# Residual and second norm of a token block in halves and quarters, and a projection product split around the first query

### What is the reference?

```python
y_x = jnp.concatenate([fourier_branch(proj_x, w_fmix), y_x_ssm], axis=-1) @ w_out
x = x + gm_x * rms_norm(y_x, g_post_mix)
hx2 = modulate(rms_norm(x, g_pre_ffn), sf_x, cf_x)      # h * (1 + scale) + shift
...
q = (tb @ w_query).reshape(tbn, PEER_HEADS, PEER_KEY_DIM)
s1 = jnp.einsum('thd,hkd->thk', q[..., :PEER_HALF], sub_keys_1)
s2 = jnp.einsum('thd,hkd->thk', q[..., PEER_HALF:], sub_keys_2)
... # two top 16, top 16 of their sums -> idx, gate
u = expert_u[idx]
v = expert_v[idx]
act = jax.nn.gelu(jnp.einsum('td,thkd->thk', tb, u), approximate=False)
return jnp.einsum('thk,thkd->td', gate * act, v)
```

### What does the change do?

The order of two products is exchanged, and product (1, 1) is taken apart: its first eight weight rows run ahead of the transposes, the ninth between query 0 and its scores, and the last seven after (2, 1). The gate is multiplied into each quarter of the projected row as soon as that quarter is copied; the residual is then added in one operation on each half; the square is taken in halves; the scaling is multiplied before the norm's root is known, and root and shift follow in quarters, each of which frees four transposes. The semaphores' counts follow.

```diff
-OUT_ORDER = [(0, 0), (0, 1), (1, 0), (2, 0), (3, 0), (1, 1), (2, 1), (3, 1)]
-OUT_AHEAD = 6
+OUT_ORDER = [(0, 0), (0, 1), (1, 0), (2, 0), (3, 0), (2, 1), (1, 1), (3, 1)]
+OUT_AHEAD = 5
...
             def x1_norm(t):
-                act.wait_ge(x1_ready, t + 1)
-                A(yrow[t], xrow[t], ACT.Square, accum_out=xsq[:, t:t + 1]).then_inc(ssq_ready, 1)
+                for h in range(2):
+                    act.wait_ge(x1_ready, 2 * t + h + 1)
+                    A(at(80 + 8 * t + 4 * h, HALF), xrow[t][:, h * HALF:(h + 1) * HALF], ACT.Square,
+                      accum_out=xsq[:, 2 * t + h:2 * t + h + 1]).then_inc(ssq_ready, 1)
...
+            def gate_products(t):
+                dve.wait_ge(grow_in, 32)
+                for n in range(4):
+                    dve.wait_ge(wo_evac, OUT_ORDER.index((n, t)) + 1)
+                    y = yrow[t][:, n * NQ:(n + 1) * NQ]
+                    ins = tt(y, y, Grow[0][:, n * NQ:(n + 1) * NQ], ALU.mult)
+                step(ins)
+
             def x1_make(t):
-                dve.wait_ge(wo_evac, OUT_ORDER.index((3, t)) + 1)
...
-                step(stt(yrow[t], yrow[t], r, Grow[0], ALU.mult, ALU.mult))
-                tt(xrow[t], xrow[t], yrow[t], ALU.add).then_inc(x1_ready, 1)
+                for h in range(2):
+                    half = slice(h * HALF, (h + 1) * HALF)
+                    stt(xrow[t][:, half], yrow[t][:, half], r, xrow[t][:, half], ALU.mult, ALU.add).then_inc(x1_ready, 1)
+
+            def scale_half(t, h):
+                half = slice(h * HALF, (h + 1) * HALF)
+                dve.wait_ge(x1_ready, 2 * t + h + 1)
+                dve.wait_ge(grow_in, 48)
+                step(tt(h2row[t][:, half], xrow[t][:, half], Grow[2][:, half], ALU.mult))
...
             def h2_make(t):
...
-                step(stt(h2row[t], xrow[t], q, Grow[2], ALU.mult, ALU.mult))
                 dve.wait_ge(grow_in, 32)
-                tt(h2row[t], h2row[t], Grow[1], ALU.add).then_inc(h2_ready, 1)
-
+                for i in range(4):
+                    part = slice(i * NQ, (i + 1) * NQ)
+                    stt(h2row[t][:, part], h2row[t][:, part], q, Grow[1][:, part], ALU.mult, ALU.add).then_inc(h2_ready, 1)
+
+            gate_products(0)
             x1_make(0)
+            scale_half(0, 0)
             x1_variance(0)
+            scale_half(0, 1)
             h2_make(0)
...
                 if n == X1_AFTER:
+                    gate_products(1)
                     x1_make(1)
+                    scale_half(1, 0)
                 if n == VARIANCE_AFTER:
                     x1_variance(1)
+                    scale_half(1, 1)
...
             def h2_transposes(t):
-                pe.wait_ge(h2_ready, t + 1)
                 pe.wait_ge(wo_evac, len(OUT_ORDER)) if t else pe.wait_ge(rows_evac, 2)
                 for q in range(4):
+                    pe.wait_ge(h2_ready, 4 * t + q + 1)
...
+            w_out(1, 1, FOURIER, stop=False)
             h2_transposes(0)
             query(0)
+            w_out(1, 1, SSM[:1], start=False, stop=False)
             key_scores(0)
-            for n, t in OUT_ORDER[OUT_AHEAD:]:
-                out_product(n, t)
+            out_product(2, 1)
+            w_out(1, 1, SSM[1:], start=False).then_inc(wo_ps, 1)
+            out_product(3, 1)
```

More of the change, by code:

```diff
@@ L259, in build @@
         ysq, yss = small(8), small(2)
-        xsq, fsq, fss = small(2), small(8), small(2)
+        xsq, fsq, fss = small(4), small(8), small(2)
         warm = small(1)
@@ L484, in _ @@
             for t in range(2):
-                sp.wait_ge(x1_ready, t + 1)
+                sp.wait_ge(x1_ready, 2 * t + 2)
                 sp.dma_start(x1_dram[t * P:(t + 1) * P, :], xrow[t]).then_inc(dram_out, 16)
@@ L606, in gather_u @@
                     if n == TOPK:
-                        pool.wait_ge(h2_ready, 2)
+                        pool.wait_ge(h2_ready, 8)
                     before = [m for m in range(n) if EARLY_OF[m] == s]
@@ L869, in x1_norm @@
             def x1_norm(t):
-                act.wait_ge(x1_ready, t + 1)
-                A(yrow[t], xrow[t], ACT.Square, accum_out=xsq[:, t:t + 1]).then_inc(ssq_ready, 1)
+                for h in range(2):
+                    act.wait_ge(x1_ready, 2 * t + h + 1)
+                    A(at(80 + 8 * t + 4 * h, HALF), xrow[t][:, h * HALF:(h + 1) * HALF], ACT.Square,
+                      accum_out=xsq[:, 2 * t + h:2 * t + h + 1]).then_inc(ssq_ready, 1)
                 act.wait_ge(var_ready, ROOT_X + 2 * t + 1)
-                A(xsq[:, t:t + 1], xsq[:, t:t + 1], ACT.Sqrt).then_inc(std_ready, 1)
+                A(xsq[:, 2 * t + 1:2 * t + 2], xsq[:, 2 * t + 1:2 * t + 2], ACT.Sqrt).then_inc(std_ready, 1)
             act.wait_ge(yt_ps, 2)
@@ L894, in scores_out @@
                 if i == 1:
-                    act.wait_ge(x1_ready, 2)
+                    act.wait_ge(x1_ready, 4)
                 if u == PH:
-                    act.wait_ge(h2_ready, 2)
+                    act.wait_ge(h2_ready, 8)
                 A(scores[u // PH][:, u % PH, :] if u else first_scores, PS[:, 6 + i % 2, 0:256], ACT.Copy).then_inc(sc_evac, 1)
@@ L1363, in x1_make @@
                 dve.wait_ge(std_ready, ROOT_Y + 2 * t + 1)
-                dve.wait_ge(grow_in, 32)
                 step(V.reciprocal(r, r))
-                step(stt(yrow[t], yrow[t], r, Grow[0], ALU.mult, ALU.mult))
-                tt(xrow[t], xrow[t], yrow[t], ALU.add).then_inc(x1_ready, 1)
-            def x1_variance(t):
-                dve.wait_ge(ssq_ready, 4 + t + 1)
-                ts(xsq[:, t:t + 1], xsq[:, t:t + 1], 1.0 / D, EPS, ALU.mult, ALU.add).then_inc(var_ready, 1)
+                for h in range(2):
[6 more added lines that the diff above has]
+                step(tt(h2row[t][:, half], xrow[t][:, half], Grow[2][:, half], ALU.mult))
+            def x1_variance(t):
+                a, b = [xsq[:, 2 * t + h:2 * t + h + 1] for h in range(2)]
+                dve.wait_ge(ssq_ready, 4 + 2 * t + 1)
+                step(ts(a, a, 1.0 / D, EPS, ALU.mult, ALU.add))
+                dve.wait_ge(ssq_ready, 4 + 2 * t + 2)
+                ts(b, b, 1.0 / D, a, ALU.mult, ALU.add).then_inc(var_ready, 1)
             def h2_make(t):
-                q = xsq[:, t:t + 1]
+                q = xsq[:, 2 * t + 1:2 * t + 2]
                 dve.wait_ge(std_ready, ROOT_X + 2 * t + 1)
                 step(V.reciprocal(q, q))
-                dve.wait_ge(grow_in, 48)
-                step(stt(h2row[t], xrow[t], q, Grow[2], ALU.mult, ALU.mult))
                 dve.wait_ge(grow_in, 32)
-                tt(h2row[t], h2row[t], Grow[1], ALU.add).then_inc(h2_ready, 1)
+                for i in range(4):
+                    part = slice(i * NQ, (i + 1) * NQ)
+                    stt(h2row[t][:, part], h2row[t][:, part], q, Grow[1][:, part], ALU.mult, ALU.add).then_inc(h2_ready, 1)
+            gate_products(0)
             x1_make(0)
+            scale_half(0, 0)
             x1_variance(0)
+            scale_half(0, 1)
             h2_make(0)
```

### What did one profiled run look like?

The page is one execution under the profiler, slowest core; times in us unless marked ns, Lnnn a source line. Parts: engine busy times, 40 slices in busy tenths (PEclk is TensorE's granted clock), DMA queues, the critical chain, the costliest instruction groups (busy, mean ns, idle before and its releaser), DMA issues.

```text
span 1808.4 us, 13738 instructions
## 1 busy us (share of the span) xinstructions
PE 1472.5 (81%) x4549; PEld 708.0 (39%) x4549; DVE 1307.8 (72%) x1687; ACT 437.1 (24%) x1176; POOL 883.5 (49%) x666
## 2 busy tenths in 40 slices
PE   6999999999998855656555665678999999989963
PEld 3344464556447711111111233345444444433320
DVE  3118888777249989999998989898556566656678
ACT  3011211120112412121122687787100000000010
POOL 0012242312013788887777888775545554522242
PEclk9999999999999976666668899889999999999985
DMA  9998997899649999999999999999999999999997
GB/s 362 387 387 291 334 369 261 324 343 363 230 150 390 386 397 419 418 419 419 419 419 417 417 391 400 408 356 383 415 413 412 412 413 414 417 418 417 417 421 314
DMA packets 166101, 684.77 MB, mean 379 GB/s; under 512 B 16464, under 2 KB 21136, under 8 KB 122768
## 3 DMA queue, kind: packets, MB, share of 16 engines
q0 software_dynamic: 92160, 503.36, 69.4%
q1 hardware_dynamic: 73440, 177.41, 25.9%
q10 hardware_dynamic: 432, 3.15, 0.4%
HBM read 679.56 MB, written 4.29 MB: 378 GB/s over the span
## 4 chain that ended last, share of the span: by engine, by line
DMA 36%; PE 26%; POOL 18%; DVE 10%; issue 5%; SPq 4%; ACT 1%; DVEq 0%; POOLq 0%; ACTq 0%
DMA arena<-in_expert_v,arena 27%; POOL arena L594 18%; PE PS L1754 6%; DMA arena<-in_expert_u,arena 6%; PE PS L1643 6%; PE PS L1919 4%; SPq L404 3%; DMA arena<-in_w_mod 3%; PE PS L1977 3%; DVE arena L1449 3%; DVE arena L1484 2%; PE PS L2005 2%; DVE arena L1494 1%; PE PS L1778 1%; SPq L392 1%
## 5 line engine op out<-in xcount | busy, mean ns | idle before, releaser
L1449 DVE CUSTOM_DVE_ANT_0 arena<-arena 128x2048 f32<-128x2048 f32 x256 | 578.9, 2288 | 96.7 <-DMA arena<-in_expert_u,arena 95.7
L594 POOL DMA_INDIRECT arena<-in_expert_v,arena x256 | 397.0, 1551 | 310.6 <-DVE arena L1494 116.1
L2005 PE MATMUL PS<-arena 128*128 128x512 f32 x512 | 344.6, 811 | 231.9 <-DMA arena<-in_expert_v,arena 225.9
L594 POOL DMA_INDIRECT arena<-in_expert_u,arena x256 | 390.3, 1525 | 213.0 <-issue 72.8
L2057 PE MATMUL PS<-arena 128*128 128x512 f32 x1024 | 455.2, 600 | 15.2 <-DMA arena<-in_expert_v 12.0
L2057 PEld LDWEIGHTS PS<-arena 128*128 128x128 f32 x1024 | 192.0, 191 | 277.8 <-issue 224.3
L2005 PEld LDWEIGHTS PS<-arena 128*128 128x128 f32 x512 | 112.6, 243 | 433.7 <-DMA arena<-in_expert_v,arena 334.5
L1155 DVE SCALAR_TENSOR_TENSOR arena<-arena 128x1024 f32<-128x1024 f32 x120 | 160.9, 1341 | 21.1 <-DMA arena<-in_w_mod 18.1
L524 POOL DMA_DIRECT2D arena<-in_w_mod x128 | 68.5, 537 | 211.8 <-DVE arena L1155 172.5
L1494 DVE SCALAR_TENSOR_TENSOR arena<-arena 128x2048 f32<-128x2048 f32 x51 | 119.9, 2351 | 69.3 <-DMA arena<-in_expert_v,arena 69.0
L1006 ACT ACTIVATE arena<-arena 128x4 f32<-128x4 f32 x64 | 12.9, 202 | 555.7 <-DVE arena L1449 488.8
(11 more groups left out here) (261 smaller groups left out, 1343.7 us busy)
## 6 DMA issues: line engine op xcount, KB each, us to landing
arena<-in_w_mod POOLq DMA_DIRECT2D x128, 512.0 KB, 6.5
arena<-in_expert_v SPq DMA_DIRECT2D x128, 512.0 KB, 8.0
arena<-in_w_mod SPq DMA_DIRECT2D x32, 1024.0 KB, 14.4
arena<-in_w_in SPq DMA_DIRECT2D x28, 1024.0 KB, 14.4
arena<-in_w_out SPq DMA_DIRECT2D x15, 1024.0 KB, 14.1
arena<-in_w_query SPq DMA_DIRECT2D x9, 1024.0 KB, 12.6
arena<-in_x SPq DMA_DIRECT2D x4, 1024.0 KB, 10.3
arena<-cum_rows SPq DMA_DIRECT2D x4, 1024.0 KB, 9.6
```

Source lines behind the costliest of these rows:

```text
L594: nc.gpsimd.indirect_dma_start(slot, None, table, bass.IndirectOffsetOnAxis(ap=rows[:, n:n + 1], axis=0),).then_inc(arrived, 16)
L1449: V.tensor_tensor_reduce(out=rows, in0=rows, in1=h2row[u // PH], scale=1.0, scalar=0.0, op0=ALU.mult, op1=ALU.add, accum_out=dots[:, u % B ...
L2005: ins = M(PS[:, b, :], diag_slot[m % DIAGS], slot[:, b * NQ:(b + 1) * NQ], start=(m == 0), stop=(m == BLK - 1))
```

### How fast was the old version?

| what | us |
|---|---|
| time before, median of 3 runs | 1803.39 |
| lowest and highest run | 1802.91, 1807.11 |
| span of the profiled execution | 1808.4 |
| TensorE busy | 1472.5 (81%) |
| VectorE busy | 1307.8 (72%) |
| GpSimd busy | 883.5 (49%) |
| ScalarE busy | 437.1 (24%) |
| DMA | 684.77 MB, mean 379 GB/s |

### Faster or slower?

Change in run time: +0.87%.

The kernel after takes 1824.0 us, median of 6 runs (1813.71 to 1825.74), against 1803.15 us of before (1801.44 to 1808.27). The ratio is 1.0087, 95% interval 1.0067 to 1.0106: slower, by far more than the 0.2% that was forecast, and above the forecast range.

A forecast was written before the change was run, and what follows sets the result against it. Dependent work bounds the kernel up to the first gather, nearly full DMA engines from about 540 us. 10.0 us of moved load less 4.2 is 5.8; slack returns 2 to 3, leaving 3: 1806.5 us, between 1799 and 1812.

The forecast's parts named there:

- idle DMA time was given up: Query weights' load moved from 515.15 to near 538 us: 4.19 MB at 419 GB/s, 10.0 us more in the full stretch.
- this slack takes back 2 to 3 us: At 590 to 610 us, DMA share 0.95 as VectorE paces the gathers: this slack was to win back 2 to 3 us.
- the less likely case: None of the moved load fits into slack and the query waits: 5.8 plus 2 us, 1811 us; slower by over 0.3%, 0.33.
- Gain of the early chain: Block 0's second norm up to the first gather: last quarter about 4.7 us earlier, first gather and product (2, 1) 4.2 us.
- The end of product (3, 1): TensorE idles some 2 us before the transposes, so (3, 1) ends about 1.9 us later; block 1's quicker chain about repays that.

### Why was the prediction wrong?

The forecast was 1806.5 us (1799 to 1812), no change within 0.3%. It had seen that the moved load would cost idle DMA time and could keep a query waiting. It sized that wait wrongly and did not see what else stands behind the query.

- **The main cause of the slowdown is the later load of the query weights.** The first half of w_query goes into the buffer that product (1, 1) reads (piece 1 of w_out, token block 1). With seven weight rows of (1, 1) put behind (2, 1), the load is issued 24 us later: 37.7 us after the end of product (3, 0), the last of block 0, instead of 13.75. The kernel before with nothing but this load held back until (2, 1) took 1825.61 us against 1806.14, ratio 1.0102 (1.0072 to 1.0132), as much as the whole change (1.0087). With the split of the product alone it was 1.0099, and with the new norm alone 0.9985 (0.9968 to 1.0002).
- **Right: idle DMA time was given up.** The prediction put the moved 4.19 MB at 10.0 us of the stretch in which the DMA engines are nearly full. At 500 to 530 us the rate fell from 140 to 1 GB/s, 4.2 MB.
- **The step that failed: "this slack takes back 2 to 3 us".** It forecast that the moved load partly fits into slack of the DMA engines near 600 us, and left a wait of the query behind it, 2 us, to the less likely case. Instead TensorE waits 11.2 us: the load lands while gathers run, from issue to landing the median of its eight pieces (both halves of w_query) takes 18.4 us, before 12.8, and query 1 starts at 567.65 us. Work behind the query is held back with it, and the slack moves along: a pause of 5.90 us in which the gathers wait for VectorE, ending at 584.94 us before, comes 16.4 us later, when the query weights have landed, and the load does not fill it. At 570 to 610 us the DMA rate fell from 379 to 301 GB/s, 3.1 MB less; the stretches beside it, 530 to 570 and 610 to 650 us, took back 1.8 MB. From 530 to 650 us together 1.4 MB were lost, which at 419 GB/s is 3.2 us, where 2 to 3 us were to be won. With the 10.0 us that is 13.2 us, of 14.2 us between the two profiled spans. The load shares the engines with the gathers: the Trainium skill says in "DMA: Bandwidth & Descriptors" (Queues, rings and completion order) that each DMA engine takes turns between the queues that have work, packet by packet. The trace agrees in that both queues moved data between the load's issue and its landing, 4.7 MB in the load's queue and 6.0 MB in that of the gathers.
- **What the prediction did not look at: ScalarE's order.** The square for block 1's norm stands behind the copy of query 1 in ScalarE's program, so VectorE waited 9.4 us for a row that had been ready at 562 us, and the dots and gathers behind it too. The Trainium skill calls ScalarE's queue a strict FIFO in "PSUM — Partial Sum Buffer" (Engine vs sequencer instructions); the trace agrees, with the copy at 573.40 and the square at 573.58 us. With the square put ahead of the copy the kernel took 1816.08 us, ratio 1.0055 (1.0038 to 1.0072), and the rest of the profiled execution after product (3, 0) was 4.1 us shorter than in the kernel after. There the fifteen queries are still late (TensorE's wait is 11.4 us), and a later gather waits 5.9 us for one of them, where in the kernel before it was 3.7. How the loss divides between the late square and the late queries stays open.
- **Gain of the early chain: right in kind, too large.** The last quarter of block 0's norm was forecast 4.7 us and the first gather of expert rows 4.2 us sooner. Against the end of product (3, 0), the quarter came 14.33 - 11.07 = 3.3 us and the gather 32.01 - 28.95 = 3.1 us sooner. The shift in four quarters takes 2.74 us behind the root, more than the 2.30 us of one whole pass before; and TensorE, idle for 2.38 us ahead of the transposes, ran query 0 in 4.20 us instead of 3.59.
- **The end of product (3, 1): mis-sized.** This product, the last ahead of query 1, was forecast to end 1.9 us later; against the end of (3, 0) it came 53.1 - 48.5 = 4.6 us later. Besides the idle time TensorE waited 1.41 us until (1, 1), now next to it in the order, was copied out of the PSUM bank that (3, 1) uses too.

Some of the measured distance between the two profiled executions, 2 us, arises ahead of the change: product (3, 0) ends at 503.37 us instead of 501.40. The two spans lie 14.2 us apart and the medians 20.9 us, as the execution of the kernel before that was profiled (1808.4 us) was longer than that kernel's median (1803.15); the account in MB holds for the two profiled executions.

### What carries over to other kernels?

When a product is moved to fill a gap, look up which load waits for its buffer: a load that leaves an idle stretch of the DMA engines for a full one costs its bytes there, and here it cost more, as an engine stood still until it landed. Follow the late data also through the program order of the engines that copy it out, as work that is ready waits behind that copy. Where the rate behind a fixed moment is the same in both kernels (419 GB/s at 680 to 750 us here), the bytes moved up to it measure such a loss: they gave 13.2 us of a span that was 14.2 us longer.

### What did the runs show of the hardware?

A load that was issued sooner landed later beside more gathers. With the query weights issued at 533.38 us, in the kernel before with only that load held back, TensorE went on 36.1 us later, at 569.52 us; in the kernel after they were issued at 541.07 us, and it went on 26.6 us later, at 567.65 us. Between issue and landing the queue of the gathers moved 9.2 MB in the first and 6.0 MB in the second.

TensorE's clock fell after a short pause. The stretches of the kernel after (start and end, length, busy time of TensorE, of its weight loads, of VectorE, ScalarE and GpSimd, granted clock, DMA share, GB/s):

```profile
511.00:513.00 2.00, 0.40 (x4) 0.42 (x4) 1.93 (x4) 0.00 (x0) 0.00 (x0) 1.00 0.00 0
513.00:515.00 2.00, 2.00 (x13) 1.59 (x11) 1.44 (x3) 1.21 (x3) 0.00 (x0) 0.65 0.00 0
515.00:517.00 2.00, 2.00 (x11) 2.00 (x10) 0.00 (x0) 1.18 (x2) 0.00 (x0) 0.50 0.00 0
517.00:519.00 2.00, 2.00 (x20) 2.00 (x19) 0.00 (x0) 0.00 (x0) 0.00 (x0) 1.00 0.03 8
```

After 2.38 us without a matmul the granted clock is 0.50 at 515 to 517 us, 1.2 GHz of 2.4, although the engine was busy again; in the kernel before it stayed at 1.00 there. The pause ahead of the transposes is the change's own. It is not the cause of the loss: with only the load held back the granted clock is 1.00 in these four stretches, and the kernel is as slow.
